# Round count signalled early, sums by strips in the final norm, and tokens of two expert pairs fetched as rows and transposed

**Trace summary.** How to read it: one execution, slowest core, us unless ns; L and a number is a source line. 1 busy time by engine, 2 the same in 40 slices (tenths; PEclk the granted TensorE clock), 3 DMA queues, 4 the chain that set the end, 5 groups by cost and what they waited for, 6 DMA issues and landing times.

```text
span 998.2 us, 23486 instructions
## 1 busy us (share of the span) xinstructions
PE 978.4 (98%) x10071; PEld 796.5 (80%) x10071; DVE 526.6 (53%) x907; ACT 382.5 (38%) x572; POOL 92.8 (9%) x105
## 2 busy tenths in 40 slices
PE   8999999999999999999999999899999999999995
PEld 7999999799999999999999968645564564465453
DVE  6899865578666665576896556401121211222123
ACT  6786453266555544446764334400010020011003
POOL 5122121010000000011122102100000000000000
PEclk9999999999999999999999999898999999999999
DMA  9545669845445554344556996677999999999981
GB/s 363 169 167 185 257 260 385 353 169 211 168 185 194 215 208 159 136 156 186 176 212 244 389 393 214 285 259 300 425 424 394 427 422 421 421 422 421 413 361 44
DMA packets 34826, 279.31 MB, mean 280 GB/s; under 512 B 3936, under 2 KB 4192, under 8 KB 6960
## 3 DMA queue, kind: packets, MB, share of 16 engines
q1 hardware_dynamic: 33776, 273.00, 69.8%
q0 software_dynamic: 960, 4.97, 1.3%
HBM read 272.46 MB, written 5.50 MB: 278 GB/s over the span
## 4 chain that ended last, share of the span: by engine, by line
PE 92%; DVE 3%; ACT 2%; issue 1%; POOL 1%; DMA 1%; SPq 0%; POOLq 0%; DVEq 0%; ACTq 0%
PE ps L2167 29%; PE ps L1720 17%; PE ps L1721 16%; PE ps L1722 16%; PE ps L2089 2%; PE ps L1966 1%; PE ps L2000 1%; PE ps L1986 1%; PE ps L1940 1%; PE ps L2202 1%; PE ps L2179 1%; ACT whi L646 1%; PE ps L1865 1%; DVE wlo L1060 1%; DMA raw<-dense_in_dram 1%
## 5 line engine op out<-in xcount | busy, mean ns | idle before, releaser
L1060 DVE TENSOR_TENSOR wlo<-raw,whi 128x1024 fp32r<-128x1024 f32 (+1 forms) x180 | 238.8, 1344 | 85.0 <-ACT whi L646 78.9
L1720 PE MATMUL ps<-a_hi,whi 128*128 128x264 f32 x928 | 265.9, 287 | 2.5 <-DVE a_lo L1100 1.3
L1721 PE MATMUL ps<-a_lo,whi 128*128 128x264 f32 x928 | 263.0, 283 | 0.0
L1722 PE MATMUL ps<-a_hi,wlo 128*128 128x264 f32 x928 | 262.9, 283 | 0.0
L646 ACT ACTIVATE whi<-raw 128x1024 fp32r<-128x1024 f32 (+1 forms) x179 | 191.6, 1083 | 133.1 <-PE ps L1722 124.5
L1720 PEld LDWEIGHTS ps<-a_hi,whi 128*128 128x128 f32 x928 | 174.7, 188 | 4.9 <-issue 1.5
L1721 PEld LDWEIGHTS ps<-a_lo,whi 128*128 128x128 f32 x928 | 174.9, 188 | 0.3
L1722 PEld LDWEIGHTS ps<-a_hi,wlo 128*128 128x128 f32 x928 | 174.0, 188 | 0.0
L2167 PE MATMUL ps<-raw,xg 128*32 128x352 f32 x1280 | 99.9, 466 | 0.0
L2167 PE MATMUL ps<-wide,xg 128*32 128x352 f32 x1280 | 99.7, 469 | 0.0
L2167 PEld LDWEIGHTS ps<-wide,xg 128*32 128x32 f32 x1280 | 41.8, 112 | 54.1 <-issue 53.8
(11 more groups left out here) (329 smaller groups left out, 1519.5 us busy)
## 6 DMA issues: line engine op xcount, KB each, us to landing
raw<-dense_in_dram SPq DMA_DIRECT2D x59, 1024.0 KB, 4.8
raw<-moe_in_dram SPq DMA_DIRECT2D x32, 1408.0 KB, 11.0
wide<-moe_in_dram SPq DMA_DIRECT2D x32, 1408.0 KB, 9.6
raw<-gu_in_dram SPq DMA_DIRECT2D x22, 1024.0 KB, 4.8
raw<-moe_in_dram SPq DMA_DIRECT2D x12, 1536.0 KB, 10.9
wide<-moe_in_dram SPq DMA_DIRECT2D x12, 1536.0 KB, 14.2
raw<-cache_in_dram SPq DMA_DIRECT2D x12, 1024.0 KB, 8.2
wcache<-cache_in_dram SPq DMA_DIRECT2D x12, 1024.0 KB, 8.2
```

The source lines that it names most:

```text
L1060: dve.tensor_tensor(wlo[m % 4][:, 0:w], raw[:, k % RAWS, c:c + w], whi[m % 4][:, 0:w].bitcast(f32), ALU.subtract).then_inc(lo_done, 1)
L1720: pe.matmul(out, w_hi, m_hi_, start=first, stop=False)
L1721: pe.matmul(out, w_hi, m_lo_, start=False, stop=False)
L1722: return pe.matmul(out, w_lo, m_hi_, start=False, stop=last)
```

**Starting point.**

| | before |
|---|---|
| median of 3 runs | 1000.97 us (999.42 to 1001.01) |
| the profiled execution: time, span | 999.99 us, 998.2 us |
| busy share of the span | PE 98%, PEld 80%, DVE 53%, ACT 38%, POOL 9% |
| chain that ended last | PE 92%, DVE 3%, ACT 2%, issue 1%, POOL 1%, DMA 1% |
| of it, the experts' matmuls (line 2167) | 29% |
| HBM | 272.46 MB read, 5.50 MB written, 278 GB/s over the span |

**Task.**

```python
def moe_swiglu(h, w_router, w_gate, w_up, w_down):      # h: 264 x 1024, 8 experts of width 1408
    logits = (h @ w_router).astype(jnp.float32)
    top_v, top_i = lax.top_k(logits, TOP_K)             # TOP_K = 2
    gates = jax.nn.softmax(top_v, axis=-1)
    combine = jnp.sum(jax.nn.one_hot(top_i, N_EXPERTS, dtype=jnp.float32) * gates[..., None], axis=-2)
    out = jnp.zeros_like(h)
    for e in range(N_EXPERTS):
        out = out + combine[..., e:e + 1].astype(h.dtype) * swiglu(h, w_gate[e], w_up[e], w_down[e])
    return out
...
    return x + f                                        # then the final norm:
def rms_norm(x, g):
    y = x * lax.rsqrt(jnp.mean(x * x, axis=-1, keepdims=True) + EPS)
    return y * g
```

**Modification.** The number of rounds is computed on VectorE before the one-hot matrices of the second expert and the combine weights, and has a semaphore of its own, on which ScalarE and TensorE enter the loop; SyncE still waits for `route`. The gather of group 1 of the first pair moves ahead of the loop, and groups 2 and 3 take both experts' columns, so `gather_small` keeps four of its eight feature tiles.

For pairs 1 and 2 the one-hot gather goes: the normalised-input rows (1024 floats for each token) are written to an internal DRAM tensor, each slot's token number comes out of the slot matmul as two more columns of `sel`, GpSimd fetches the 96 and 64 rows by indirect DMA, and TensorE transposes them. Pair 3 and the first pair keep the one-hot gather.

At the end, the first two matmuls of each output tile (the larger expert) run before the wait for the smaller expert's values, in eight banks. The sum of squares is made by quarters of the tokens, each on 32 partitions, so root and reciprocal work on 66 columns in place of 264, and four matmuls with a constant matrix spread the reciprocals to all partitions in PSUM. The GpSimd adds go.

```diff
+SEL = 128 + 2 * 8 + 4
+TOKEN = SEL - 2
...
+            def fetch():
+
+                for e in range(2):
+                    pool.indirect_dma_start(
+                        out=xtok[e][0:CAPS[e]], out_offset=None, in_=h_dram,
+                        in_offset=bass.IndirectOffsetOnAxis(ap=row_u[0:CAPS[e], e:e + 1], axis=0)).then_inc(xt_full, 16)
+
+            pool.wait_ge(tk_cp, 12)
+            pool.dma_start(hsam[0:DEC], hts[DEC:2 * DEC].bitcast(f32)).then_inc(s_hsam, 16)
+            for t in range(2):
+                pool.wait_ge(h_tok, t + 1)
+                pool.dma_start(h_dram[128 * t:128 * t + 128], htok[:, t]).then_inc(s_rows, 16)
+            pool.wait_ge(h_tok, 3)
+            pool.dma_start(h_dram[SEQ:T], hsam[0:DEC]).then_inc(s_rows, 16)
+            pool.wait_ge(s_rows, 48)
+            pool.tensor_tensor(seen[:], epsb[:], epsb[:], ALU.add).then_inc(row_seen, 1)
+            pool.wait_ge(route, 1)
+            rounds = pool.value_load(cnt_i[0:1, 0:1], min_val=1, max_val=3)
+            with pool.Fori(0, rounds) as r:
+                with pool.Fori(0, 2) as p:
+                    it, fetched = r * 4 + p, r * 2 + p
+                    pool.wait_ge(row_ready, it + 2)
+                    pool.wait_ge(ga_mm, it * 4 + 4)
+                    pool.wait_ge(row_seen, fetched + 1)
+                    pool.tensor_tensor(seen[:], epsb[:], epsb[:], ALU.add).then_inc(row_seen, 1)
+                    fetch()
...
-            gathered(0, (0,), CAPS[0])
+            gathered(0, (0, 1), CAPS[0])
             load_table(ACT.Silu)
-            act.wait_ge(route, 1)
+            act.wait_ge(rounds_known, 1)
...
-                        gathered(it, (1, 2, 3), CAPS[0])
+                        gathered(it, (2, 3), SLOTS)
...
-            root("fin", 1.0 / D)
+            act.wait_ge(n_ss, order["fin"] + 1)
+            act.activation(rt[:, 0:QT], ps[:, 0, 0:QT], ACT.Sqrt, bias=epsb[:, 0:1], scale=1.0 / D).then_inc(n_rt, 1)
...
+                        chain(dve.tensor_copy(sel[:, 0:2, TOKEN], tok_i[:, 0:2]))
+                        chain(dve.tensor_copy(sel[0:DEC, 2, TOKEN:TOKEN + 1], tok_i[0:DEC, 2:3]))
...
+            for r in (1, 2):
+                chain(dve.tensor_scalar(cnt[:, 4 * r - 4:4 * r - 3], ps[:, 3, 0:1], CAPS[0] * r + 0.5, None, ALU.is_gt))
+                for e in range(2):
+                    chain(dve.tensor_scalar(cnt[:, 4 * r - 3 + e:4 * r - 2 + e], loads[:, 3 * e:3 * e + 1],
+                                            E * (CAPS[e] * r + 1) - 0.5, None, ALU.is_gt))
...
+            for r in (1, 2):
+                chain(dve.tensor_reduce(cnt[:, 4 * r - 1:4 * r], cnt[:, 4 * r - 4:4 * r - 1], AX.X, ALU.max))
...
+            chain(dve.scalar_tensor_tensor(out=cnt[:, 0:1], in0=cnt[:, 3:4], scalar=1.0, in1=cnt[:, 7:8], op0=ALU.add,
+                                           op1=ALU.add))
...
+            dve.tensor_copy(cnt_i[:, 0:1], cnt[:, 0:1]).then_inc(rounds_known, 1)
+            chain(dve.tensor_scalar(cnt_i[:, 1:2], cnt[:, 0:1], 4.0, -1.0, ALU.mult, ALU.add))
...
             one_hot(0, 1).then_inc(oh_ready, 1)
-            for r in (1, 2):
-                chain(dve.tensor_scalar(cnt[:, 4 * r - 4:4 * r - 3], ps[:, 3, 0:1], CAPS[0] * r + 0.5, None, ALU.is_gt))
-                for e in range(2):
-                    chain(dve.tensor_scalar(cnt[:, 4 * r - 3 + e:4 * r - 2 + e], loads[:, 3 * e:3 * e + 1],
-                                            E * (CAPS[e] * r + 1) - 0.5, None, ALU.is_gt))
             dve.wait_ge(g_exp, 1)
...
+                    dve.tensor_reduce(row_f[0:w, u:u + 1], got[:, :, TOKEN], AX.X, ALU.add)
...
+                dve.tensor_copy(row_u[0:CAPS[0]], row_f[0:CAPS[0]]).then_inc(row_ready, 1)
...
+            dve.wait_ge(tk_cp, 12)
+            for t in range(2):
+                dve.tensor_tensor(htok[:, t], ht[:, t, 0].bitcast(f32), ht[:, t, 1].bitcast(f32), ALU.add)\
+                    .then_inc(h_tok, 1)
+            dve.wait_ge(s_hsam, 16)
+            dve.tensor_tensor(hsam[0:DEC], hsam[0:DEC], hts[0:DEC].bitcast(f32), ALU.add).then_inc(h_tok, 1)
...
-            root_reciprocal("fin")
+            dve.wait_ge(n_rt, order["fin"] + 1)
+            dve.reciprocal(rstd[:, 0:QT], rt[:, 0:QT]).then_inc(fin_r, 1)
+            dve.wait_ge(fin_spread, 1)
             for k in range(4):
-                dve.scalar_tensor_tensor(out=hf[:, k], in0=x[:, k], scalar=col(0, "g_fin", k), in1=rstd[:],
-                                         op0=ALU.mult, op1=ALU.mult).then_inc(n_h, 1)
+                dve.scalar_tensor_tensor(out=hf[:, k].rearrange("p (g c) -> p g c", c=QT),
+                                         in0=x[:, k].rearrange("p (g c) -> p g c", c=QT), scalar=col(0, "g_fin", k),
+                                         in1=ps[:, 4:8, 0:QT], op0=ALU.mult, op1=ALU.mult).then_inc(n_h, 1)
             for k in (4, 6):
                 dve.wait_ge(fin_g, k - 2)
-                dve.tensor_tensor(hf[:, k:k + 2], hf[:, k:k + 2], over_pair(rstd), ALU.mult).then_inc(n_h, 2)
+                both = hf[:, k:k + 2].rearrange("p k (g c) -> p k g c", c=QT)
+                dve.tensor_tensor(both, both, ps[:, 4:8, 0:QT].unsqueeze(1).to_broadcast([128, 2, 4, QT]),
+                                  ALU.mult).then_inc(n_h, 2)
...
-                for k in range(KT):
+                for k in range(4):
...
+            def gather_rows(fetched):
+
+                pe.wait_ge(xt_full, fetched * 32)
+                for e in range(2):
+                    for f in range(KT):
+                        c, w = (f % 2) * SLOTS + SLOT0[e], CAPS[e]
+                        last = pe.transpose(ps[:, gather_bank(f // 2), c:c + w],
+                                            xtok[e][0:w, f * 128:f * 128 + 128], ident[0:w, 0:w])
+                        if e and f % 2:
+                            last.then_inc(ga_mm, 1)
+
             pe.wait_ge(oh_ready, 1)
             pe.wait_ge(tk_cp, 9)
             gather_group(0)
-            pe.wait_ge(route, 1)
+            gather_group(1)
+            pe.wait_ge(rounds_known, 1)
...
+                    def scatter_large(f, bank, turned_in):
+
+                        w = slice((f % 2) * 128, (f % 2) * 128 + 128)
+                        for j, part in enumerate((a_hi, a_lo)):
+                            pe.matmul(ps[:, bank, 0:T], y_part(part, 0, f // 2)[0:96, w], turned_in[0:96, 0], start=j == 0,
+                                      stop=False)
+
+                    def scatter_small(f, bank, turned_in):
+
+                        w = slice((f % 2) * 128, (f % 2) * 128 + 128)
+                        pe.matmul(ps[:, bank, 0:T], y_part(a_hi, 1, f // 2)[:, w], turned_in[:, 1], start=False,
+                                  stop=True).then_inc(scat_mm, 1)
+
                     def scatter(it, p):
 
+                        pe.wait_ge(ga_cp, it * 4 + 7)
+                        pe.wait_ge(y_l, it * 4 + 4)
                         for f in range(KT):
                             if f >= 4:
                                 pe.wait_ge(scat_add, it * 8 + (f + 5))
+                            scatter_large(f, scatter_bank(f, False), oht[:, p % 2])
+                            scatter_small(f, scatter_bank(f, False), oht[:, p % 2])
+
+                    def scatter_end(it, p):
+
+                        pe.wait_ge(y_l, it * 4 + 2)
+                        for f in range(7):
+                            if f == 2:
+                                pe.wait_ge(ga_cp, it * 4 + 6)
+                            scatter_large(f, scatter_bank(f, True), oht[:, p % 2])
+                        for f in range(KT):
+                            if f == 0:
+                                pe.wait_ge(y_l, it * 4 + 3)
+                            elif f == 4:
+                                pe.wait_ge(y_l, it * 4 + 4)
+                            elif f == 7:
+                                scatter_large(f, scatter_bank(f, True), oht[:, p % 2])
+                            scatter_small(f, scatter_bank(f, True), oht[:, p % 2])
...
                     for u in range(PAIR_CHUNKS):
                         if p == 0 and u == 0:
                             pe.wait_ge(scat_add, it * 8 + 8)
-                            gather_group(1)
                             pe.wait_ge(tk_cp, 12)
                         moe_chunk(u)
+                        if p == 0 and u == 0:
+                            pe.wait_ge(oh_ready, it + 2)
                         if p == 0 and u < 2:
-                            gather_group(u + 2)
+                            gather_group(u + 2, SLOTS)
                         if p == 0 and u == 2:
-                            pe.wait_ge(oh_ready, it + 2)
                             pe.wait_ge(comb_ready, 1)
                             slots((3, 4))
                         if p == 0 and u == 6:
...
                             slots((6, 7))
                         if u == 17:
                             turn(1)
```

(80 more changed lines are left out.)

**Estimate beforehand.** TensorE was taken to bound the kernel between 643 and 981 us, transfers close behind. Savings of 4.5, 7 and 3 us, together 14.5 to 15, less 2 taken back, gave 988 us, 8 times in 10 between 983 and 994.

**After the run.** The edit saved 1.2% of the run time.

The changed kernel takes 988.82 us (median of 4, 987.85 to 989.40) against 1000.62 us for the kernel before: ratio 0.9884, 95% interval 0.9870 to 0.9898. It is faster by about 11.8 us. The profiled execution has a span of 987.6 us (before 998.2 us).

A forecast was written before the change was run, and what follows sets the result against it.

The forecast's parts named there:

- start: Before the experts' first weights: second group's gather ahead of the loop 2.4 us, earlier round count 2 us, together 4.5 us.
- gathers, net: TensorE's gathers in the expert pairs: transposes and a halved small gather, less one more group, save 7 us net.
- end: Final norm: sums directly after the last square, reciprocal on a quarter of the columns, less spreading matmuls: 3 us saved.
- taken back by the transfers: Weight transfers in the pairs: most of the lead is used up, some chunks may arrive late; 2 us taken back.
- Transposes in place of a one-hot gather: Two later pairs: sixteen transposes, about 1.6 us, replace a full gather of 4.6 us, saving 3 us each.
- Half the small gather: First pair: half of its small gather goes, saving about 2.3 us.
- The extra group after the last pair: One more gather group after the last pair costs TensorE 1.2 us.
- The lead: End of the weight stream: last bytes land some 11.8 us before the last weights are used up, margin for faster TensorE.
- The fetches: Row traffic beside the weights: 1.3 MB fetched through already full transfers, 3 us at 421 GB/s.
- The row fetch as a delay of its own, the strongest way to the other side: Fetches queue behind weights, TensorE stands about 10 us before each transposed pair, weights late: 1005 us; slower 0.07.

**Why the prediction was right, and where it missed.**

The main cause is the start: the experts' matmuls begin earlier, and TensorE works through the first pair of experts faster. With the new start alone (round count early, one gather group ahead of the loop, half of the small gather) the kernel before fell from 1000.23 to 990.01 us, 10.2 us; with the old start put back the changed kernel took 998.48 us against 988.82 us. The changes at the end give 2.6 us in the traces, and the fetched rows give nothing: without them the kernel took 987.96 us. The prediction was 988 us and the time 988.82 us, but it is luck that it came so near: 4.3 us that no step had were gained, and the transfers took back 8.0 us instead of 2 us.

| us gained | forecast | in the traces |
|---|---|---|
| start | 4.5 | 3.6 |
| granted clock | 0 | 4.3 |
| gathers, net | 7 | 8.0 |
| end | 3 | 2.6 |
| taken back by the transfers | -2 | -8.0 |
| sum | 12.5 | 10.5 (the spans differ by 10.6) |

- The start. 4.5 us were forecast for the earlier round count and a gather group moved ahead of the loop. The first weights began at 642.28 us instead of 645.88 us, in an execution whose routing mask came 1.04 us later (637.75 us instead of 636.71 us): 4.6 us. Right.
- The clock, in no step of the forecast. Before, TensorE stood 3.79 us ahead of the loop and the granted clock was 0.57 from 645 to 650 us, so the first 48 matmuls took 5.38 us; after, the clock stays at 1.00 and they take 3.76 us. With the old start put back TensorE stood as long, and the clock was 0.50 in the same stretch. Before, it fell again in the last matmuls of the small gather, to 0.50 from 680 to 685 us, and the 112 matmuls behind it took 11.12 us; after, 8.42 us. Together 4.3 us gained. The Trainium skill, in "TensorE: Matmul & The Clock Gate", section "Part 1: The HAM clock gate", says that the clock is gated to 1.2 GHz after the engine has been idle; the first of the two falls agrees, the second came while TensorE was shown busy.

The two stretches before (TensorE's clock is the third number from the end), and the same after:

```profile
645.00:650.00 5.00, 5.00 (x41) 2.24 (x44) 0.00 (x0) 0.33 (x1) 0.00 (x0) 0.57 0.01 3
680.00:685.00 5.00, 5.00 (x36) 2.60 (x39) 0.93 (x2) 0.60 (x1) 0.00 (x0) 0.50 0.56 233
...
645.00:650.00 5.00, 5.00 (x66) 2.69 (x62) 3.92 (x10) 0.44 (x1) 1.62 (x3) 1.00 0.48 135
680.00:685.00 5.00, 5.00 (x71) 2.50 (x63) 1.28 (x3) 0.75 (x2) 0.00 (x0) 1.00 0.98 387
```

- The gathers. Transposes in place of a one-hot gather were forecast at 1.6 us instead of 4.6 us, and measured 1.46 us instead of 4.62 us. Half the small gather was forecast at 2.3 us, and went from 5.18 to 2.35 us, 2.8 us. The extra group after the last pair costs 1.1 us, forecast 1.2 us. Right in TensorE's own work.
- What the transfers take back. This step failed by its size: 2 us were forecast, and 8.0 us lost. With a quarter of most gate and up weights left out the waits were gone, the last three pairs took 230.6 us instead of 238.6 us, and the kernel 980.66 us. The mechanism was as forecast: weights land ahead of their use, and a faster TensorE and the rows' traffic use up this lead. But both sizes in it were wrong.
  - The lead was read as 11.8 us, from the bytes moved in the last 26.5 us. By the landing times in the trace the last chunk landed 9.1 us before the last weights' end, and what counts is the chunk with the shortest lead from its landing to its first matmul: 5.9 us in the kernel before, 6.6 us in the changed kernel without rows. Little is regained on the way: a pair of the kernel before moved 421 GB/s x 82.41 us = 34.7 MB, which is 82.0 us at the 423 GB/s reached with a share of 1.01, 0.4 us less than TensorE needs.
  - The fetches were priced at 3 us, their 1.3 MB at 421 GB/s. While they ran, the transfers moved 378 GB/s over 24 us and 357 GB/s over 17 us, rows included, and without rows 424 and 422 GB/s in the same stretches. With 0.66 MB of rows a pair, each fetch left 1.76 MB of weights behind, as an estimate 4.2 us at 423 GB/s, 8.3 us for both.
  - So 6.3 us from TensorE and 8.3 us from the fetches came upon a lead of 6.6 us, and 8.0 us were too much, as much as was lost. Chunks came late from 782 us on, in the middle of pair 1. With the one-hot gathers put back and the rows still fetched, TensorE already waited 2.7 us. Transposes without the fetches were not run; by this sum they would just have fitted into the lead.
- The row fetch as a delay of its own, the strongest way to the other side, did not happen. The fetches landed in 11.0 to 14.2 us and the transposes waited for none. They did queue with the weights, whose median time to landing went from 9.6 to 15.7 us up to 17.6 to 24.2 us; without rows it was 9.6 to 15.3 us. The Trainium skill ("Trainium Kernel Development and Optimization", section "Key Constraints") says that transfers issued from different engines run on the same 16 DMA engines and interleave; the trace agrees, with a share of 1.01 and less moved for the weights where both run.
- The end. 3 us were forecast, and 16.70 us became 14.13 us, 2.6 us. The sums end 1.62 us after their start behind the last square, and the reciprocal takes 0.57 us instead of 1.80 us.

The Trainium skill puts the ceiling of the ports into SBUF at 435 GB/s ("DMA: Bandwidth & Descriptors", section "Where 436 GB/s comes from"); the pair that ran at the limit here shows 423 GB/s.

**What to carry to other kernels.**

Where a stream of weights runs near its rate limit, read the lead of each chunk from its landing to its first matmul: what a faster engine and new traffic take together is free up to the shortest lead (6.6 us here) and comes back as waits beyond it. Price new traffic by what the weights lose while it runs (8.3 us here), and not by its bytes (3 us). In a ring of slots, the consumer's first chunks also start the transfers, so time saved before the ring begins to turn was kept here (10.2 us). Before paying traffic for compute, make the trade with the traffic alone and with the compute alone.

**What the runs showed of the hardware that was not expected.**

The granted clock of TensorE fell while the engine was shown as busy without a gap: in the whole small gather of 40 matmuls, from 674.72 us on, four matmuls took 1.04 us instead of 0.61 us, in a kernel whose only wait ahead of it was 0.4 us, some 30 us earlier. With 20 of those matmuls in a row it stayed at 1.00. Why it falls there is open; the runs show only that it comes with that stretch, and that it cost some 4 us with the gather's own time in the medians (ratio 0.9920 against 0.9881).

While GpSimd's fetches of single rows of 4 KB ran beside the weights, the transfers moved 357 to 378 GB/s at a share of 1.01, and 422 to 424 GB/s at the same share without them. Why is open as well.
